# Prompt attention with units of a short and a long query tile in turn, and an output bank for each tile

### What does this kernel compute?

```python
def nsa_attend(q, qpos, gn, ck, cv, cend, n_slc, gather_sel, kw, vw, kwpos):
    o_cmp, p_cmp = attend_shared(q, ck, cv, cend[None, :] <= qpos[:, None])
    ...                       # top-16 of 16 blocks of 64 tokens: with 1024 keys all blocks
    o_sel = attend_gathered(q, k_sel, v_sel, kpos <= qpos[None, :, None, None])
    wmask = ((kwpos[None, :] >= 0) & (kwpos[None, :] <= qpos[:, None])
             & (kwpos[None, :] > qpos[:, None] - WINDOW))
    o_win, _ = attend_shared(q, kw, vw, wmask)
    o = gn[..., 0:1] * o_cmp + gn[..., 1:2] * o_sel + gn[..., 2:3] * o_win
    return o.reshape(B, Q, NSA_WIDTH)
```

### What does the change do?

The list of units is put in another order, and all that was computed from the position of a unit (`u // 9`, `t % 2`, `g % 2`) now comes from tables. Tiles are taken in pairs (0, 7), (1, 6), (2, 5), (3, 4). In a pair come the compressed unit and the first `sel` and `win` unit of the short tile, then those of the long tile, and then for each further group `sel` short, `sel` long, `win` short, `win` long. The two output banks go by the running number of the tile and group, so that a bank belongs to the short or to the long tile. No operation on data is added, removed or resized.

```diff
-        units = [(t, n // 2, ("sel", "win")[n % 2]) if n >= 0 else (t, None, "cmp") for t in range(NT) for n in range(-1, 8)]
+        units = []
+        for short, long in ((0, 7), (1, 6), (2, 5), (3, 4)):
+            for t in (short, long):
+                units += [(t, None, "cmp"), (t, 0, "sel"), (t, 0, "win")]
+            units += [(t, g, kind) for g in range(1, G) for kind in ("sel", "win") for t in (short, long)]
+        plain_before = [sum(x[2] != "cmp" for x in units[:u]) for u in range(len(units))]
+        cmp_units = [u for u, x in enumerate(units) if x[2] == "cmp"]
+        cmp_no = {units[u][0]: n for n, u in enumerate(cmp_units)}
+        pair_of = {x[:2]: n for n, x in enumerate(x for x in units if x[2] == "sel")}
+        first_far = min(u for u, x in enumerate(units) if x[2] == "win" and x[0] >= 4)
...
         def plain(u):
-            return u - u // 9 - 1
+            return plain_before[u]
+
+        def pair(u):
+            return pair_of[units[u][:2]]
+
+        def cmp_user(n):
+            t = units[cmp_units[n]][0]
+            return max(v for v, x in enumerate(units) if x[0] == t and x[2] == "sel")
...
-                    o_ps = out[g % 2]
+                    o_ps = out[pair(u) % 2]
...
-                        if t or g >= 2:
-                            pe.wait_ge(out_kept, G * t + g - 1)
-                        pe.matmul(o_ps[:, 0:P], cv_both[:], c_turned[:, t % 2, g], start=True, stop=False, skip_group_check=True)
+                        if pair(u) >= 2:
+                            pe.wait_ge(out_kept, pair(u) - 1)
+                        pe.matmul(o_ps[:, 0:P], cv_both[:], c_turned[:, cmp_no[t] % 2, g], start=True, stop=False, skip_group_check=True)
...
                     if units[u][2] == "cmp":
-                        if units[u][0] >= 2:
-                            eng.wait_ge(pv, 8 * (units[u][0] - 1))
-                        dst, r = c_turned[:, units[u][0] % 2], BOTH
+                        n = cmp_no[units[u][0]]
+                        if n >= 2:
+                            eng.wait_ge(pv, plain(cmp_user(n - 2)) + 1)
+                        dst, r = c_turned[:, n % 2], BOTH
```

More of the change, by code:

```diff
@@ L1458, in _, with shift, norm_cmp @@
             def _(pool):
[L1459 to L1465, removed]
+                def shift(n):
+                    pool.wait_ge(c_low, n + 1)
+                    pool.tensor_tensor(cs[:, n % 2], cs[:, n % 2], cmx[:, n % 2].unsqueeze(2).to_broadcast([P, 8, CMP]), ALU.subtract).then_inc(c_shift, 1)
+                def norm_cmp(n):
+                    pool.wait_ge(c_factor, n + 1)
+                    pool.tensor_tensor(cs[:, n % 2], cs[:, n % 2], ctotal[:, n % 2].unsqueeze(2).to_broadcast([P, 8, CMP]), ALU.mult).then_inc(c_normed, 1)
                 def norm(u):
@@ L1480, in _ @@
                         if units[u + 1][2] == "cmp":
-                            norm_cmp(units[u + 1][0])
+                            norm_cmp(cmp_no[units[u + 1][0]])
                         else:
@@ L1484, in _ @@
                     if u + 3 < len(units) and units[u + 3][2] == "cmp":
-                        shift(units[u + 3][0])
+                        shift(cmp_no[units[u + 3][0]])
             @block.tensor
@@ L1515, in turn @@
                         if kind == "cmp":
-                            pe.wait_ge(c_normed, t + 1)
+                            pe.wait_ge(c_normed, cmp_no[t] + 1)
                         else:
@@ L1523, in turn @@
                             if kind == "cmp":
-                                src = cs[:, t % 2, 2 * b:2 * b + 2].rearrange("p h n -> p (h n)")
+                                src = cs[:, cmp_no[t] % 2, 2 * b:2 * b + 2].rearrange("p h n -> p (h n)")
                                 last = pe.transpose(tp[q % 2][0:BOTH, at], src, ident[:])
@@ L1562, in keep @@
             def keep(eng, copy, which, u, half):
-                for n, (h, b0, b1) in enumerate(groups(u)):
-                    q = first_group[u] + n
-                    if q % 2 != which or n // 2 != half:
+                for x, (h, b0, b1) in enumerate(groups(u)):
+                    q = first_group[u] + x
+                    if q % 2 != which or x // 2 != half:
                         continue
@@ L1585, in exp @@
                     if kind == "cmp":
-                        act.wait_ge(c_shift, t + 1)
-                        flat_cs = cs[:, t % 2].rearrange("p h n -> p (h n)")
+                        act.wait_ge(c_shift, cmp_no[t] + 1)
+                        flat_cs = cs[:, cmp_no[t] % 2].rearrange("p h n -> p (h n)")
                         act.activation(flat_cs, flat_cs, ACT.Exp).then_inc(c_exp, 1)
@@ L1599, in keep_out @@
                     act.wait_ge(pv, plain(u) + 1)
-                    act.copy(oT[:, g, t * P:(t + 1) * P], out[g % 2][:, 0:P]).then_inc(out_kept, 1)
+                    act.copy(oT[:, g, t * P:(t + 1) * P], out[pair(u) % 2][:, 0:P]).then_inc(out_kept, 1)
                 exp(0)
@@ L1623, in lower @@
                         s = s_banks[2 * (first_piece[u] % 2)]
-                        if t >= 2:
-                            dve.wait_ge(pt, first_group[u - 18] + 1)
-                        dve.tensor_tensor(cs[:, t % 2], s[:, 0:8 * CMP].rearrange("p (h n) -> p h n", h=8),
+                        c = cmp_no[t]
+                        if c >= 2:
+                            dve.wait_ge(pt, first_group[cmp_units[c - 2]] + 1)
+                        dve.tensor_tensor(cs[:, c % 2], s[:, 0:8 * CMP].rearrange("p (h n) -> p h n", h=8),
                                           hidden[:, t].unsqueeze(1).to_broadcast([P, 8, CMP]), ALU.add).then_inc(lowered, 1)
                         dve.wait_ge(lowered, first_low[u + 1])
-                        ch(dve.tensor_reduce(cmx[:, t % 2], cs[:, t % 2], X, ALU.max))
-                        dve.tensor_scalar(cmx[:, t % 2], cmx[:, t % 2], NEG / 10, None, ALU.max).then_inc(c_low, 1)
+                        ch(dve.tensor_reduce(cmx[:, c % 2], cs[:, c % 2], X, ALU.max))
+                        dve.tensor_scalar(cmx[:, c % 2], cmx[:, c % 2], NEG / 10, None, ALU.max).then_inc(c_low, 1)
                         return
@@ L1633, in lower @@
                     mask = window if kind == "win" and t >= 4 else causal[:, NP - n:NP]
-                    if kind == "win" and t == 4:
+                    if u == first_far:
                         dve.wait_ge(window_in, 16)
@@ L1649, in divide @@
                     if kind == "cmp":
-                        s = t % 2
-                        dve.wait_ge(c_exp, t + 1)
+                        s = cmp_no[t] % 2
+                        dve.wait_ge(c_exp, cmp_no[t] + 1)
                         ch(dve.tensor_reduce(ctotal[:, s], cs[:, s], X, ALU.add))
```

### What did one profiled run look like?

How to read it: one execution, slowest core, us unless ns; L and a number is a source line. 1 busy time by engine, 2 the same in 40 slices (tenths; PEclk the granted TensorE clock), 3 DMA queues, 4 the chain that set the end, 5 groups by cost and what they waited for, 6 DMA issues and landing times. The chain is left out here.

```text
span 2214.8 us, 38450 instructions
## 1 busy us (share of the span) xinstructions
PE 2118.7 (96%) x14076; PEld 1962.7 (89%) x14076; DVE 929.5 (42%) x1958; ACT 551.1 (25%) x1151; POOL 611.8 (28%) x531
## 2 busy tenths in 40 slices
PE   7999999988989999799999988999999999999998
PEld 6999999965855767599999878999999999999997
DVE  4111111186336676455661346563333333333335
ACT  5002211122326655222030332221111111111112
POOL 2233322245224444412212322212212122121220
PEclk9999999999979999899999999999999999999999
DMA  6212222394323000544212432110211112111121
GB/s 199 55 47 62 72 90 93 127 262 151 90 62 136 1 2 1 142 146 146 85 39 67 191 120 62 46 49 29 67 31 55 48 33 62 33 53 48 33 62 78
DMA packets 206648, 175.77 MB, mean 79 GB/s; under 512 B 25867, under 2 KB 186348, under 8 KB 205963
## 3 DMA queue, kind: packets, MB, share of 16 engines
q1 hardware_dynamic: 197450, 152.96, 22.7%
q10 hardware_dynamic: 4448, 11.81, 1.5%
q0 software_dynamic: 4640, 9.61, 1.5%
HBM read 147.02 MB, written 27.39 MB: 79 GB/s over the span
## 5 line engine op out<-in xcount | busy, mean ns | idle before, releaser
L152 POOL TENSOR_TENSOR tail_w_lo<-mem_last_slot,tail_w_hi 128x1024 fp32r<-128x1024 f32 (+1 forms) x94 | 183.3, 1950 | 689.8 <-ACT tail_w_hi L140 689.8
L191 PE MATMUL ff_psum<-tail_hi,tail_w_hi 128*128 128x352 f32 x1056 | 341.2, 323 | 1.0 <-PEq L2112 1.0
L192 PE MATMUL ff_psum<-tail_lo,tail_w_hi 128*128 128x352 f32 x1056 | 338.5, 321 | 0.0
L193 PE MATMUL ff_psum<-tail_hi,tail_w_lo 128*128 128x352 f32 x1056 | 338.2, 320 | 0.0
L191 PE MATMUL bank<-mix_hi,in_w_hi 128*128 128x352 f32 x840 | 271.9, 324 | 1.3 <-issue 1.3
L192 PE MATMUL bank<-mix_lo,in_w_hi 128*128 128x352 f32 x840 | 270.0, 321 | 0.0
L193 PE MATMUL bank<-mix_hi,in_w_lo 128*128 128x352 f32 x840 | 269.9, 321 | 0.0
L140 ACT CAST tail_w_hi<-mem_last_slot 128x1024 fp32r<-128x1024 f32 (+1 forms) x94 | 81.2, 863 | 509.3 <-PE ff_psum L193 433.4
L191 PEld LDWEIGHTS ff_psum<-tail_hi,tail_w_hi 128*128 128x128 f32 x1056 | 198.1, 188 | 2.0 <-issue 1.5
L192 PEld LDWEIGHTS ff_psum<-tail_lo,tail_w_hi 128*128 128x128 f32 x1056 | 198.4, 188 | 0.1
L193 PEld LDWEIGHTS ff_psum<-tail_hi,tail_w_lo 128*128 128x128 f32 x1056 | 197.9, 187 | 0.0
(11 more groups left out here) (394 smaller groups left out, 3822.2 us busy)
## 6 DMA issues: line engine op xcount, KB each, us to landing
in_raw<-w_in SPq DMA_DIRECT2D x70, 256.0 KB, 3.2
mem_last_slot<-w_gate SPq DMA_DIRECT2D x44, 256.0 KB, 3.2
mem_last_slot<-w_up SPq DMA_DIRECT2D x44, 256.0 KB, 3.3
mem_last_slot<-w_down SPq DMA_DIRECT2D x80, 128.0 KB, 2.2
gate_kept<-x_first ACTq DMA_DIRECT2D x16, 528.0 KB, 2.7
uv<-gate_kept SPq DMA_DIRECT2D x16, 528.0 KB, 4.6
mem_ring<-cache_mem_v SPq DMA_DIRECT2D x8, 1024.0 KB, 13.2
mem_ring<-cache_mem_k SPq DMA_DIRECT2D x7, 1024.0 KB, 7.0
```

The costliest lines, as they stand in the source:

```text
L152: pool.tensor_tensor(lo, raw, hi.bitcast(F32), ALU.subtract).then_inc(self.split, 1)
L191: pe.matmul(out, hi, x_hi, start=k == 0, stop=False)
L192: pe.matmul(out, hi, x_lo, start=False, stop=False)
L193: last = pe.matmul(out, lo, x_hi, start=False, stop=k == len(terms) - 1)
```

### How fast was the old version?

| what | value |
|---|---|
| median of 3 runs (lowest, highest) | 2217.68 us (2217.27, 2217.82) |
| span of the profiled execution | 2214.8 us |
| TensorE matmul busy, share of the span | 2118.7 us, 96% |
| ScalarE, VectorE, GpSimd busy | 551.1, 929.5, 611.8 us |
| first and last prompt transpose (line 1527) | 640.5 and 882.9 us |
| TensorE busy in 648 to 656 us, granted clock | 8.00 of 8.00 us, 0.50 |
| TensorE busy in 656 to 664 us, granted clock | 6.08 of 8.00 us, 0.99 |
| TensorE busy in 715 to 730 us, granted clock | 15.00 of 15.00 us, 1.00 |
| TensorE busy in 775 to 790 us, granted clock | 13.81 of 15.00 us, 1.00 |

### What did the forecast say?

The prediction took TensorE to bound the prompt attention. Its terms summed to 8 + 5 + 5 - 6 = +12 us, taken as 9 since waits may overlap, giving 2226.7 us, range 2212 to 2238.

### What happened to the run time?

Change in run time: +0.60%.

The kernel became slower: 2231.81 us, the median of 4 runs (2227.75 to 2232.50), against 2217.75 us (2217.27 to 2219.11) for the kernel before in the same sessions. The ratio is 1.0060, with a 95% interval of 1.0048 to 1.0072. The profiled execution has a span of 2230.7 us and a time of its own of 2232.35 us.

A forecast was written before the change was run, and what follows sets the result against it.

The forecast's parts named there:

- new waits beside short units: Prompt attention: the new order changes which units are neighbours, so it can win waits back and make new ones; slower 0.65.
- waits for ScalarE's copies: Long units' second-half copies behind exponentials: TensorE waits 1.5 us, eight times in tiles 0 and 7, 8 us; tiles 1 and 6, 5.
- The compressed units, forecast at 5 us: A long tile's compressed unit has only two short units to hide its chain: about 1.3 us in each of four.
- The waits to be won back, forecast at 6 us: Perhaps 6 us of today's TensorE waits go, set against the new ones; about 7 us left without tile 0's first 4.4.
- the rival outcome: ScalarE's copies come early enough, dense long units lift the clock sooner: 7 us of waits gone, 2210 us; faster 0.18.

### Why the direction was right and the largest term was wrong

The forecast was slower, 2226.7 us in a range of 2212 to 2238; the kernel went from 2217.75 to 2231.81 us. The direction held, and so did the general reason, new waits beside short units. That the number came near was luck: the largest term of the sum, waits for ScalarE's copies, measured a small part of its size, and the largest measured term, waits for VectorE's copies, was not in the sum.

**The main cause of the measured loss.** In the stage TensorE issued the same 2128 matmuls but stood idle for 29.8 us instead of 17.2. Of these 12.6 us, 12.3 are waits for VectorE's copies of transposed groups out of the two banks: 17.0 us against 4.7. The copies came too late for the work that TensorE had in front of them: a short unit beside a long one gives it little, and the copy often stands in VectorE's queue behind masks or behind the sums of a compressed unit. Two steps, made in both orders, show it. With the softmax of the compressed units left out, the new order stood 7.2 us over the old one (2 to 12 by the intervals) and not 14.1. With copies of 128 columns instead of up to 512 as well, the difference was -0.6 us. The difference in idle time tells the same more soberly: 12.6 us, then 8.1, then 4.0. The last 4.0 us are by name mostly waits for copies (6.5 us against 2.1), and 4.0 us less busy time at a higher granted clock balanced them.

**The wait for ScalarE, forecast at 13 us, was mis-sized.** The step was: ScalarE copies the second half of a long unit behind 3.2 us of its own work, TensorE reaches it after 1.7 us, so 1.5 us are lost, eight times in the pair of tiles 0 and 7 and some more in the next. The trace shows four such waits in that pair, of 0.51, 0.30, 0.51 and 0.30 us, and none in the next. The total for ScalarE's copies is 1.6 us, and the kernel before had 1.6 us of them too, in other places. At one of them ScalarE's chain was 2.7 us long, from 677.00 to 679.68, since its reads of 0.19 us overlap the next exponential; TensorE's scores and values took 0.93 us, not the estimated 0.75; and TensorE was late besides, since in those microseconds it waited 0.34 and 0.40 us for VectorE's copies. With the copies at selected and window units cut to 128 columns and no softmax of the compressed units, the place that showed 0.30 us showed 1.08 us, twice. The difference, 0.78 us, is about what TensorE had waited there for VectorE (0.74 us). So one such wait, laid bare, is not far from the forecast; the waits for VectorE hid most of it, and there were four such places, not eight. With ScalarE's copies put before the exponentials the 1.6 us of waits were gone and idle time fell by 1.5 us; the kernel stood 10.3 us over the one before and not 14.1, with overlapping intervals. That is about a tenth of the forecast term.

**The copies of VectorE were left out of the forecast.** Of their 17.0 us of waits 12.8 lie at the selected and window units. A copy of four blocks takes 0.69 us, and the scores of a one-block unit 0.49 us, its values 0.44: twice in the pair (0, 7) both differences are waited for, 1.5 us together. The larger part lies in the later pairs, where such a copy often stood behind masks in VectorE's queue. At the borders of the pairs it stood behind the sums of a compressed unit and the masks of another, and TensorE waited 1.30 to 1.47 us, three times. With VectorE's copies put ahead of its masks, named waits for them fell by 8.0 us and idle time by 3.9, since scores and compressed units then waited more. The same exchange in the old order won nothing, so between the two orders 8.2 us of the 12.6 us of idle time were left, about as many as without the softmax of the compressed units. The Trainium skill says in "PSUM — Partial Sum Buffer" (Engine vs sequencer instructions) that VectorE's queue is strictly first in, first out. The trace agrees: the copy at 708.33 us ran directly behind a mask, though the transposes that it copies had ended at 707.34.

**A shift of work was not seen in the diff.** Each compressed unit has an odd number of groups, one, and turns over which engine copies which group. In the new order 72 copies of four blocks fell to VectorE and 16 to ScalarE, against 40 and 48, and VectorE's busy time in the stage rose from 169.8 to 180.1 us. With the old shares given back, and the new order kept, the kernel took 2227.25 us, 8.5 over its kernel before, and had 2.8 us less idle time. That is a minor part, and by its interval (1.0025 to 1.0051 against 1.0048 to 1.0072) not cleanly apart from nothing.

**The compressed units, forecast at 5 us, came out near that, in part for another reason.** The step was that a long tile's compressed unit has only short units to hide its softmax chain, 1.3 us in each of four. In the trace these four waits are 1.27, 1.19, 1.04 and 0.41 us, 3.9 us in all; but the kernel before already had 2.5 us of such waits besides the one at the very first unit, so by name the chain cost about 1.5 us more. Another 4.0 us are waits for VectorE's copies at the short tiles' compressed units, which the forecast did not name. The long tile's compressed unit, put ahead of the short tile's in three of four pairs, brought 2225.64 us, 7.3 over before and 3.6 us less idle time; that order also gave ScalarE some copies back. Leaving the chain out in both orders took away a third of the extra idle time and half of the loss in time, and with it VectorE's part in the chain.

**The waits to be won back, forecast at 6 us, were not won.** They were taken from the waits for compressed units and for VectorE's copies, and both rose. What fell instead were waits for GpSimd's normalising at the selected and window units, from 3.5 to 0.8 us. The clock gave back 1.8 us of busy time, which the forecast had left to the rival outcome: the mean granted clock from 630 to 665 us rose from 0.63 to 0.76.

**What stays open.** The profiled stage is 10.8 us longer, and the medians differ by 14.1; outside the stage the runs of either order scatter by some us. How much of the loss each of the causes has alone was not separated: the softmax of the compressed units, the place of the copies behind masks, and the length of the copies all meet in VectorE's queue.

### What carries over to other kernels?

A software pipeline over units hides a fixed latency, here a copy of 0.69 us or a chain over four engines, behind the work of the neighbours; mixing long with short units keeps the mean and takes the cover away from every second place. So compare, place by place, the work that stands between two uses of one buffer with the time that frees the buffer, together with what stands ahead of it in the queue of the engine that frees it; and do so for all engines that free it, and not only for the one whose queue looks worst. And where buffers or engines are dealt out by a running number, count after a reorder who gets the large pieces: 32 large copies changed the engine here without one line about copies in the diff. The Trainium skill advises in "Perfetto Trace Analysis" (Matmuls) to rotate groups through banks so that the copy of one overlaps the next one's matmuls. The kernel does so with two banks, and here that was not enough where 0.44 to 0.49 us of matmuls stood against a copy of 0.69 us.

### What was not expected of the hardware?

TensorE ran at its lower clock long into the stage although it was busy: before the change it was busy for 9.23 of 10.00 us from 640 to 650 us at a granted clock of 0.50, which lasted to 656 us, 26 us after the stage's first matmul. With the new order the window from 640 to 650 us had a mean granted clock of 0.75 at 9.05 us busy. The new order had a higher clock over the stage in each of the four pairs of runs that differ in the order alone (0.97 against 0.95, 0.99 against 0.97, 0.98 against 0.95, 0.99 against 0.96), with 1.8, 2.2, 4.6 and 4.0 us less busy time for the same matmuls. So the loss of the order, told in idle time, was larger than the stage's length shows.
